# A decoder layer step on one core: the first modulation weights in pieces of 256 columns, two row blocks of shift and scale a step, and x asked for ahead of the second piece

## What was changed

The 8 first pieces are cut the other way: piece q holds all 8 row blocks of the contraction by 256 columns, even pieces of the shift, odd pieces of the scale (columns 256i and 1024 + 256i, with i = q // 2). Rows in HBM are thus 1 KiB instead of 2 KiB. Each piece is 8 matmuls of 256 columns, two in each strip of 32 columns, and both pieces of a step lie in the two halves of one bank. `ada_turn` is unchanged but yields shift and scale of two feature blocks, and `ada_add` writes them as two groups. `modulate_pair(p)` now waits for step p alone.

The orders are changed to go with it. SyncE asks for x before piece 1, and for `load_first(0)` before piece 2; the loads of x, pieces and first weights alternate from there. TensorE turns x after piece 0 and runs `first_mm(0)` after turn 0. ScalarE and VectorE run the same four-step loop.

```diff
         def ada_part(q):
-            j, a = ADA_ORDER[q // 2], q % 2
+            j, a = q // 2, q % 2
+            if q < N_ADA0:
+                return w_ada_v[:, :, D * a + 256 * j:D * a + 256 * j + 256]
             return w_ada_v[:, 4 * a:4 * a + 4, 512 * j:512 * j + 512]
...
-        load_start(1)
         sp.dma_start(x_tok[:, 0:2, :], x_prompt.rearrange("a (t p) d -> p (a t) d", p=128)).then_inc(x_in, 16)
         sp.dma_start(x_tok[0:SAMPLE, 2, :], x_sample.rearrange("b t d -> (b t) d")).then_inc(x_in, 16)
+        load_start(1)
+        load_first(0)
         load_start(2)
         load_start(3)
+        load_first(1)
         load_start(4)
         load_start(5)
-        load_first(0)
-        load_first(1)
+        load_first(2)
         load_start(6)
         load_start(7)
-        load_first(2)
         load_first(3)
...
+    def ada_first(pe, q):
+
+        i, a, src = q // 2, q % 2, ada_s[ADA_BUF[q]][:].rearrange("p k n -> p (k n)")
+        pe.wait_ge(start_in[ADA_BUF[q]], 16 * ADA_BUF[:q + 1].count(ADA_BUF[q]))
+        if a == 0 and i >= 2:
+            pe.wait_ge(ada_mod, i - 1)
+        for kk in range(KT):
+            mm = nc.tensor.matmul(psum[32 * (kk % 4):32 * (kk % 4) + 32, ADA_BANK[i], 256 * a:256 * a + 256], c_z[:, kk, :],
+                                  src[:, 256 * kk:256 * kk + 256], start=(kk < 4), stop=(kk >= 4), skip_group_check=True)
+        mm.then_inc(ada_used, 1)
+
...
         pe.wait_ge(c_ready, 1)
-        ada_start(pe, 0)
-        ada_start(pe, 1)
-        ada_turn(pe, 0)
+        ada_first(pe, 0)
         pe.wait_ge(rows_ready, 1)
         turn_x()
-        ada_start(pe, 2)
-        ada_start(pe, 3)
+        ada_first(pe, 1)
+        ada_turn(pe, 0)
+        first_mm(pe, 0)
+        ada_first(pe, 2)
+        ada_first(pe, 3)
+        first_mm(pe, 1)
         ada_turn(pe, 1)
-        ada_start(pe, 4)
-        ada_start(pe, 5)
-        first_mm(pe, 0)
+        ada_first(pe, 4)
+        first_mm(pe, 2)
+        ada_first(pe, 5)
+        first_mm(pe, 3)
         ada_turn(pe, 2)
-        first_mm(pe, 1)
-        ada_start(pe, 6)
-        ada_start(pe, 7)
-        first_mm(pe, 2, 0, 3)
+        ada_first(pe, 6)
+        ada_first(pe, 7)
+        first_mm(pe, 4)
         ada_turn(pe, 3)
-        first_mm(pe, 2, 3, FIRST_N)
-        for k in range(3, KT):
+        for k in range(5, KT):
             first_mm(pe, k)
...
         def modulate_pair(p):
-            dve.wait_ge(ada_mod, 2 if p < 2 else 4)
+            dve.wait_ge(ada_mod, p + 1)
...
+        for p in range(4):
+            if p in (1, 2):
+                lo_static(dve, 2 * p)
+                lo_static(dve, 2 * p + 1)
+            if p == 3:
+                lo_static(dve, 6)
+            ada_add(p)
+            modulate_pair(p)
+            if p == 0:
+                lo_static(dve, 0)
+            rest_of(qkvg, 2 * p, h_hi, h_lo)
+            if p == 0:
+                lo_static(dve, 1)
+            rest_of(qkvg, 2 * p + 1, h_hi, h_lo)
+            if p == 3:
+                lo_static(dve, 7)
```

More of the change, by code:

```diff
@@ L161, in block_at @@
     return t[:, bass.ds(blk, 1), :].rearrange("p a t -> p (a t)")
-ADA_ORDER = (0, 2, 1, 3, 4, 5, 6, 7, 8, 9, 10, 11)
 ADA_BANK = (6, 7, 6, 7, 6, 7, 6, 7, 6, 7, 5, 7)
@@ L557, in load_start @@
                 sp.wait_ge(ada_used, last[-1] + 1)
-            sp.dma_start(ada_s[ADA_BUF[q]][:], ada_part(q)).then_inc(start_in[ADA_BUF[q]], 16)
+            dst = ada_s[ADA_BUF[q]][:]
+            if q < N_ADA0:
+                dst = dst.rearrange("p k n -> p (k n)").rearrange("p (k n) -> p k n", k=KT)
+            sp.dma_start(dst, ada_part(q)).then_inc(start_in[ADA_BUF[q]], 16)
         def load_first(n):
@@ L1210, in h_leading @@
             nc.scalar.activation(act_hi[:, k, :], qkvg[:, k, :], ACT.Copy).then_inc(h_hi, 1)
-        ada_rows(0)
         for j in range(2):
@@ L1216, in _ @@
                                  ACT.Copy).then_inc(x_ready_act, 1)
[L1217 to L1234, removed]
+        for p in range(4):
+            ada_rows(p)
+            hi_static(act, 2 * p)
+            hi_static(act, 2 * p + 1)
+            h_leading(2 * p)
+            h_leading(2 * p + 1)
+        for nb in range(8, 11):
             hi_static(act, nb)
@@ L1465, in ada_add @@
         def ada_add(i):
-            j = ADA_ORDER[i]
+            j = i
             dve.wait_ge(ada_turned, i + 1)
+            if i < 4:
+                V.tensor_tensor(mod[:, 0:16, :].rearrange("p (s m) c -> p s m c", s=2)[:, :, 2 * i:2 * i + 2, :],
+                                psum[:, ADA_BANK[i], 0:36].rearrange("p (s m c) -> p s m c", s=2, m=2),
+                                lnp[:, 0:16].rearrange("p (s m) -> p s m", s=2)[:, :, 2 * i:2 * i + 2].unsqueeze(3)
+                                .broadcast_to([128, 2, 2, 9]), ALU.add).then_inc(ada_mod, 1)
+                return
             V.tensor_tensor(mod[:, 4 * j:4 * j + 4, :], psum[:, ADA_BANK[i], 0:36].rearrange("p (h c) -> p h c", h=4),
@@ L1492, in modulate_pair @@
             modulate_prompt(qkvg, xT, 2 * p + 1, 0, 1, h_ready)
-        ada_add(0)
         for j in range(2):
```

## The program it belongs to

```python
mod = (silu(c) @ w_ada + b_ada).reshape(B, 6, 1, D_MODEL)       # w_ada (1024, 6144)
sh1, sc1, g1, sh2, sc2, g2 = [mod[:, i] for i in range(6)]
h = x * (1 + sc1) + sh1
qa, ka, va, qb, kb, vb, ga, gb = split(h @ w_in, ...)            # w_in (1024, 5120)
... rotary, two attention branches, updated caches, gates ...
x = layer_norm(ALPHA * x + g1 * (merged @ w_o)) ; then the SwiGLU FFN with sh2, sc2, g2
```

## Baseline

| | |
|---|---|
| median of 3 runs | 548.40 us (546.83 to 549.36) |
| the profiled execution's own time | 547.36 us |
| its span, first to last instruction | 545.8 us |
| TensorE (PE) busy | 505.8 us, 93% of the span |
| VectorE (DVE) busy | 290.1 us, 53% |
| ScalarE (ACT) busy | 223.0 us, 41% |
| DMA | 116.75 MB, mean 214 GB/s |

### Profiler output for the unedited kernel

How to read it: one execution, slowest core, us unless ns; L and a number is a source line. 1 busy time by engine, 2 the same in 40 slices (tenths; PEclk the granted TensorE clock), 3 DMA queues, 4 the chain that set the end, 5 groups by cost and what they waited for, 6 DMA issues and landing times.

```text
span 545.8 us, 9902 instructions
## 1 busy us (share of the span) xinstructions
PE 505.8 (93%) x3859; PEld 460.2 (84%) x3859; DVE 290.1 (53%) x548; ACT 223.0 (41%) x370; POOL 89.0 (16%) x127
## 2 busy tenths in 40 slices
PE   3989999998999799998999799999999999999980
PEld 1578988888788698895999599999999999999980
DVE  0266675757435354343875767545544544346356
ACT  1145333315434544356434455464444443333311
POOL 1000111126900000000244408210011100000005
PEclk9999999999999899999999889999999999999996
DMA  8999995495768920655443717997678754354002
GB/s 272 406 409 373 392 323 203 161 375 161 260 217 253 344 81 1 202 189 177 133 143 98 248 54 236 366 317 249 230 253 262 266 190 162 115 180 169 1 0 86
DMA packets 81356, 116.75 MB, mean 214 GB/s; under 512 B 3595, under 2 KB 59083, under 8 KB 80804
## 3 DMA queue, kind: packets, MB, share of 16 engines
q1 hardware_dynamic: 79428, 102.76, 55.4%
q0 software_dynamic: 1888, 13.44, 6.9%
HBM read 112.90 MB, written 13.57 MB: 232 GB/s over the span
## 4 chain that ended last, share of the span: by engine, by line
PE 76%; DMA 10%; DVE 4%; SPq 3%; issue 2%; ACT 2%; POOL 1%; POOLq 0%; ACTq 0%; DVEq 0%
PE psum L721 21%; PE psum L723 19%; PE psum L722 19%; DMA raw<-in_w_in 6%; DMA raw<-in_w_up 4%; PE psum L742 3%; PE psum L871 3%; PE psum L987 2%; PE psum L973 1%; DMA ada_s<-in_w_ada 1%; PE psum L756 1%; ACT w_hi L484 1%; PE psum L931 1%; PE psum L940 1%; PE psum L885 1%
## 5 line engine op out<-in xcount | busy, mean ns | idle before, releaser
L489 DVE TENSOR_TENSOR w_lo<-raw,w_hi 128x1024 fp32r<-128x1024 f32 (+1 forms) x120 | 147.0, 1227 | 157.2 <-ACT w_hi L484 156.8
L721 PE MATMUL psum<-act_hi,w_hi 128*128 128x288 f32 x736 | 223.2, 303 | 7.1 <-DVE act_lo L1753 2.9
L722 PE MATMUL psum<-act_lo,w_hi 128*128 128x288 f32 x736 | 218.4, 297 | 0.0
L723 PE MATMUL psum<-act_hi,w_lo 128*128 128x288 f32 x736 | 217.8, 296 | 0.0
L484 ACT ACTIVATE w_hi<-raw 128x1024 fp32r<-128x1024 f32 (+1 forms) x120 | 124.6, 1041 | 121.9 <-PE psum L723 93.2
L721 PEld LDWEIGHTS psum<-act_hi,w_hi 128*128 128x128 f32 x736 | 139.4, 189 | 20.2 <-issue 14.3
L723 PEld LDWEIGHTS psum<-act_hi,w_lo 128*128 128x128 f32 x736 | 139.8, 190 | 0.0
L722 PEld LDWEIGHTS psum<-act_lo,w_hi 128*128 128x128 f32 x736 | 139.7, 190 | 0.1
L721 PE MATMUL psum<-f_hi,w_hi 128*128 128x288 f32 x176 | 52.4, 298 | 0.6 <-DVE f_t L1790 0.6
L722 PE MATMUL psum<-f_lo,w_hi 128*128 128x288 f32 x176 | 51.9, 295 | 0.0
L723 PE MATMUL psum<-f_hi,w_lo 128*128 128x288 f32 x176 | 51.8, 294 | 0.0
(11 more groups left out here) (194 smaller groups left out, 560.7 us busy)
## 6 DMA issues: line engine op xcount, KB each, us to landing
raw<-in_w_up SPq DMA_DIRECT2D x22, 1024.0 KB, 5.8
ada_s<-in_w_ada SPq DMA_DIRECT2D x20, 1024.0 KB, 10.4
raw<-in_w_in SPq DMA_DIRECT2D x17, 1024.0 KB, 7.8
raw<-in_w_down SPq DMA_DIRECT2D x10, 1024.0 KB, 5.1
out<-in_cache_kv_a POOLq DMA_DIRECT2D x16, 504.0 KB, 6.4
raw<-in_w_ada SPq DMA_DIRECT2D x4, 1024.0 KB, 6.7
raw<-in_w_o SPq DMA_DIRECT2D x4, 1024.0 KB, 4.9
raw<-in_w_in SPq DMA_DIRECT2D x4, 768.0 KB, 12.9
```

The costliest lines, as they stand in the source:

```text
L489: nc.vector.tensor_tensor(part(w_lo, slot4, by_rows), raw_half(rslot, hh, by_rows), part(w_hi, slot4, by_rows).bitcast(F32), ALU.subtract) ...
L721: nc.tensor.matmul(out, hi_l, hi_r, start=start, stop=False, skip_group_check=True)
L722: nc.tensor.matmul(out, hi_l, lo_r, start=False, stop=False, skip_group_check=True)
L723: return nc.tensor.matmul(out, lo_l, hi_r, start=False, stop=stop, skip_group_check=True)
```

## Forecast, written ahead of the run

TensorE was taken to bound the kernel after 28.76 us. Start 24.1 + first_mm 19.4 + pieces 5.6 + turns 2.6 + waits 1.8 + low clock 2.3 = 55.8 against 52.56 us: 3.2 later, 551.6 us, range 547.0 to 554.0.

## Measured

The edit hardly moved the run time (+0.41%).

The changed kernel took 550.33 us (median of 20 runs, 547.88 to 556.73) against 547.67 us for the kernel before in as many (546.24 to 554.29). The ratio is 1.0041, 95% interval 1.0024 to 1.0057, or 2.2 us on 548 (one disturbed run of the changed kernel is left out of the ratio). The forecast was 1.0058, 3.2 us.

The account below looks back on a forecast made before the run.

Parts of the forecast that it names:

- first_mm(0) at 24.1 us: Start of the first product on TensorE: summed from x's landing at 12.2 us, 4.6 us earlier than before.
- Work behind the start: TensorE after first_mm(0) starts: eight first_mm 19.4 us, six pieces 5.6 us, three turns 2.6 us.
- The unknown cut of 8 x 256 columns: Each piece on TensorE: four sets of four strips at 256 columns, taken as 0.93 us, at most 0.15 us more.
- New waits: TensorE waits for VectorE's chain: 1.35 us ahead of first_mm(2), 0.4 behind turn 2, none behind turn 3; 1.8 us.
- Low clock, 2.3 us: TensorE at its lower level in first_mm(0) after idling some 3 us: 2.3 us, between 1.9 and 3.6.
- the clock is up before first_mm(0): Start of TensorE's first product: upper level already there, 2.3 us falls away, +0.9 us, 549.3 us; chance 0.15.
- Transfers covered: DMA queue: eight pieces cost 3.6 us more, but piece 7 lands at 38 us, needed about 44; nothing paid.
- The shift stays: After first_mm(7): TensorE is busy the next 47 us, so the 3.2 us late at its end remain in the total.
- the absorbing rival: Later in the kernel: the shift is absorbed in a TensorE wait that does not follow it, 548.4 us; chance 0.18.
- The likeliest case: Whole kernel: first product ends 3.2 us later, 551.6 us, own range 549.9 to 553.4; chance 0.53.
- The rival on the other side: First product: TensorE follows the transfers, ending at 49.5 us, 545.3 us, or half that gain, 547; chance 0.09.

Follow-up runs that it names:

- The two runs with warm-up: Changed kernel plus 12 useless matmuls in TensorE's idle time ahead of first_mm(0), run twice: 550.99 us (1.0049) and 549.83 us (1.0027 to the kernel before).
- the 2 KiB run: Changed kernel with its first eight transfers in rows of 2 KiB again, first modulation computed from wrong weights: 549.28 us, 1.0046 to the kernel before.
- The first experiment: Changed kernel with pieces 2 and 3 moved ahead of first_mm(0) on TensorE: 546.53 us, 0.9968 to the kernel before.
- the pipelined order with 2 KiB rows: Changed kernel with pieces 2 and 3 ahead of first_mm(0), turns ahead of odd first_mm, first eight transfers in 2 KiB rows: 546.03 us, 0.9953 to before.

## Review

### Why the prediction held, point by point

- **first_mm(0) at 24.1 us**: 24.79 and 22.91 us in two executions. x was there at 12.69 and 12.54 us (12.2 forecast); going ahead of piece 1 was worth 1.75 us to it, not 2.55. The chain of pieces, copy, turn and VectorE was as summed in the first. That all of it runs at the lower level is true of that one alone and missed as a general statement: of the eleven profiles with x's transposes ahead of piece 1, eight have piece 1 at 1.07 us, the upper level, and three at 1.94.
- **Work behind the start**: pieces 1.87 a pair (28.63 to 30.50) and 1.00 for a single one (38.80 to 39.80), turns 0.88. The unknown cut of 8 x 256 columns cost what two sets of 512 did: right. The 1.00 is a single piece with its change-over; forecast 0.93. From start to end the sum gave 31.7 us, and 31.45 were measured.
- **New waits**: 1.32 and 0.45 us, forecast 1.35 and 0.4, and none ahead of the third step. Right, and removed by moving the turns.
- **Low clock, 2.3 us**: the term that was mis-sized. `first_mm(0)` took 3.84 us, 1.4 more than at the upper level, in the profile with the late rise, and 2.0 more in the other, where a start 1.9 us earlier paid for it. The two runs with warm-up show no price of it in the time. The Trainium skill ("TensorE: Matmul & The Clock Gate", Part 1) has activity release the throttle, and finds that the moment differs from run to run; the trace agrees, with a first rise at 16.9 us in one execution of the same kernel and 27.7 in another. I had taken one execution's rise as that of all. The prediction held the transposes of the kernel before against that rule; in the eight profiles the rise came within the same transposes. The 2.3 us did not fall away with it, as the rival "the clock is up before first_mm(0)" had it, because the clock fell again in the wait of 3.0 us.
- **Transfers covered**: right (TensorE waited for no piece from 2 to 7, and the 2 KiB run gained nothing), but the price named for a missing cover, 3.6 us, was three times too high. I had taken 348 GB/s from the mixer's weights, also in rows of 1 KiB; the pieces moved at 386.
- **The shift stays**: 3.7 us at 56 us, 3.4 at 133.7, 3.3 at the end. Right for the profiled pair, but not as a constant: at 287.8 us it was 4.9, behind a low stretch at 248 us that the kernel before does not have. The second profile was 2.4 us behind at 55 us, 3.9 at 134 and 1.4 at the end. So the absorbing rival falls for one pair and is not settled for all, and that the first pair ends at 3.3 beside a forecast of 3.2 is in part luck.
- **Size and chance**: 3.2 us forecast, 2.2 measured. Slower by over 0.5% was given the largest chance, 0.53, and the measured 0.41% lies just under that line. The sum was checked against one pair of profiles, 3.3 us apart; the medians are 2.7 us apart, and the ratio gives 2.2. The likeliest case's own range also does not add up: its additions give 554.2 us as the upper end, not 553.4.

The rival on the other side, TensorE keeping up with the transfers, named the right goal and the wrong condition. I had asked for a high clock through the transposes. The first profile with warm-up has the clock up from the transposes to the end of `first_mm(7)`, and still ended it at 52.80 us, not at 49.5. What gave an earlier end was the order: pieces 2 and 3 into the wait, turns ahead, and the banks emptied first, 0.9940.

### What stays open

How much of each difference belongs to the low stretches. In the first profile with warm-up, 0.56 us went into a wait at 55.29 us and 0.8 into a longer wait for a bank copy at 127 us, and a low clock stretch of 3.4 us at 129 us took 1.7. Between 30 and 530 us an execution had one to five such stretches. They differ between executions of one kernel, and no run here fixes where they fall. That the warm-up gains nothing in the median is measured; the two kinds of start and these stretches account for what its two profiles show, but not for every execution.

The kernel before has one profile. How often its own clock rises early is not known, so neither is how much of the 2.2 us is the start's clock and how much the moved work. The first experiment was profiled in its longest execution, so its gain is known from the times alone. Why the pipelined order with 2 KiB rows gained 3.4 us with a load only 1.05 us earlier is likewise only read off one profile each (a low stretch behind the same wait, or none).

### What to carry to other kernels

Starting the first big product earlier is worth only what then lies behind its start: count what stood in waiting time before and now stands on the busy engine. Work whose data are there belongs into the wait for another engine's chain, and the small step that feeds that chain goes ahead of the large block of work that can hide it. One profile is one execution: before a mark in it is set beside another run's, see that the clock was the same at the start of both. An engine that becomes early meets the next in-order engine's oldest wait, so look at what stands ahead of the release it needs.

### What the runs showed of the hardware that was not expected

- Rows of 1 KiB moved at 386 GB/s from w_ada and 348 GB/s from w_in, both with the DMA engines at full share. The two differ in row pitch (24 and 20 KiB); the cause was not tried.
- TensorE's clock rose at 16.9 us in one execution of the changed kernel and at 27.7 in another, and fell in a wait of 3.0 us in the first. In eight of eleven profiles of this order of start it rose within the float32 transposes of x; in the one of the kernel before it did not, and in that kernel with x asked for earlier it did. At the start, the granted clock column shows 1.00 until the first fall, so durations have to be read.
